# Loading x in eight slices ahead of the weights and splitting it on two engines, in the head of an eight-core encoder step

## The chip, the cores and the metric

The kernel runs on the 8 cores of one Trainium2 chip. Core c owns 64 of the 512 prompt frames and works on a 512-frame window that ends with them (core 0 also carries the 32 sample frames). The time is that of the slowest core, in device microseconds. Every core runs the same program: TensorE (PE) multiplies, VectorE (DVE), ScalarE (ACT) and GpSimd (POOL) prepare and drain, SyncE (SP) issues the weight loads. Each engine works through its own list in order and waits on semaphores.

## The reference, cut to what matters

One layer of a hybrid encoder; the change touches the first norm and the first matmul of the first feed-forward, and the load of the recurrent state that the token mixing needs far later.

```python
def rmsnorm(x, g):
    y = x * lax.rsqrt(jnp.mean(x * x, axis=-1, keepdims=True) + EPS)
    return y * g
def half_swiglu(x, norm_g, w_in, w_out):             # d_model 1024, d_ff 2816
    h = rmsnorm(x, norm_g)
    gate, up = jnp.split(h @ w_in, 2, axis=-1)
    return x + 0.5 * ((jax.nn.silu(gate) * up) @ w_out)
def macaron_layer(x, ffn1, mix, ffn2, state_gla, cache_k, cache_v):
    x = half_swiglu(x, *ffn1)
    x, ... = token_mixing(x, *mix, state_gla, cache_k, cache_v)
    return half_swiglu(x, *ffn2), ...                # all of it in float32
```

## The kernel before, in words

Activations lie transposed: `xT` is 128 partitions x 8 k-tiles x 512 frames. Float32 precision is made of three matmuls: every operand is split into a high part (rounded to `fp32r`) and a low part (the rest), and a product is high x high + low x high + high x low. For the weights, ACT forms the high part `wH` in `split` (L854) and POOL the low part `wL` (L574; DVE takes every second unit of later stages, L1009). For the activations, DVE forms both in `split_in` (L1015 `hH` = x times gain, L1016 `hL` = x times gain minus `hH`). The factor 1/rms of the norm is applied only when a result leaves PSUM, so the matmuls can start before it is known.

Weights come in units of 128 x 1024 floats (512 KB), each loaded by one DMA of SP into one of four `raw` slots (L551). Unit u's slot is loaded again when the low part of the unit before it in that slot is done. In the first feed-forward, unit 2j holds the gate columns and unit 2j+1 the up columns of block j. `full_block` (L595) waits for a unit's low part and does 8 k-tiles x 3 = 24 matmuls into one bank of a ring of five. `first_blocks` (L645) is an exception for units 0 and 1: it goes k by k as x arrives, high x high and low x high for both units, and then does the 16 high x low matmuls.

The order of work is written out by hand in `STEPS`, and each engine walks the list. What matters here:
- **SP** issues: vec, unit 0, x tiles 0-1, unit 1, x tiles 2-3, 4-5, 6-7, units 2 and 3, and then the units for which a slot has to come free.
- **ACT** (L868 to L885): split of units 0 and 1, two DMAs of its own queue (the constant table, the recurrent state `state_s`), the squares of x (L860) for the norm, with the split of unit 2 among them. Then it walks `STEPS`, of which the first is `("NM", 0)`: it waits for the sum of squares (`norm_bank`) and makes 1/rms with Ln and Exp (L865, L866). Only the step after that, `("F1I", (0, 0))`, splits unit 3: `AHEAD` is 3, so `SPLITS_AT[0]` is `[3]`.
- **DVE** (L1048 to L1055): `split_in` for the 8 k-tiles, the sum of the squares (L1022), then the steps; the first drain (L1113) needs 1/rms.
- **PE**: `first_blocks`, then `norm(0)` (L638: a matmul of ones with the sum of squares), then the block of unit 2, that of unit 3, and so on.

Far later, at the step `("RS", 0)` after the first feed-forward, ACT issues the small loads for the mixing on its own DMA queue (L920 to L925: `gup`, `cvc`, twice the cached keys into `kst_s`, `gla_row`). DVE waits for the first four of them (`s_mixin`, L1166) before it builds the keys (`kst_o`, `kst_s`), and PE before the first gate block (L729).

Of the kernel before, what the change touches and what calls it, by code (L numbers as in the profile page):

```python
# [30 lines left out]
P = 128  # L31
# [254 lines left out]
def build(nc, a, outs):  # L286
# [4 lines left out]
    with ExitStack() as ctx:  # L291
# [143 lines left out]

        s_const = sem("s_const")
        s_vec = sem("s_vec")
        s_x = [sem(f"s_x{i}") for i in range(KD // 2)]
        s_raw = [sem(f"s_raw{i}") for i in range(RAW + sum(RAW_GROWN))]
        s_wH = sem("s_wH")  # L440
        s_low_pool = sem("s_low_pool")
# [6 lines left out]
        s_gla_row = sem("s_gla_row")  # L448
        s_fin_row = sem("s_fin_row")
        s_h = sem("s_h")  # L450
        s_sq = sem("s_sq")
        s_nrm = sem("s_nrm")
        s_acc = sem("s_acc")
# [6 lines left out]
        s_hid = sem("s_hid")  # L460
        s_hO = sem("s_hO")
        s_mixin = sem("s_mixin")
        s_kst = sem("s_kst")
        s_sp = sem("s_sp")
        s_gb = sem("s_gb")
# [62 lines left out]
        @block.sync  # L528
        def _(sp):
            def load(u):  # L530
                s, prev, _ = RAW_SLOT[u]
                n = unit_cols(u)
                if u < 2 * KF:
                    src = w_f1i[u]
                elif u < U_MIX:
                    k, part = divmod(u - 2 * KF, len(FO_SPLIT))
                    c0 = FO_SPLIT[part][0] * P
                    src = w_f1o[k][:, c0:c0 + n]
                elif u < U_F2I:
                    src = w_mix[u - U_MIX]  # L540
                else:
                    src = w_f2[u - U_F2I]
                if prev is not None:

                    sp.wait_ge(*parted(prev))
                elif s >= RAW:


                    grown = [i for i in range(len(RAW_GROWN)) if s >= RAW + sum(RAW_GROWN[:i])][-1]
                    sp.wait_ge(*emptied(*FREED_BY[grown]))  # L550
                sp.dma_start(raw[s][:, 0:n], src).then_inc(s_raw[s], 16)  # L551

            sp.dma_start(vec[:, :], vectors).then_inc(s_vec, 16)
            for i in range(KD // 2):
                if i < 2:
                    load(i)
                sp.dma_start(xT[:, 2 * i:2 * i + 2, :], x_in[:, 2 * i:2 * i + 2, :]).then_inc(s_x[i], 16)
            for u in range(2, N_UNITS):
                load(u)

            for q in range(NB):
                sp.wait_ge(s_y, q + 1)
                sp.dma_start(o_y[:, q * BC:(q + 1) * BC], xt[:, q * BC:(q + 1) * BC]).then_inc(s_out, 16)
            sp.wait_ge(s_out, 16 * (8 + NB))
# [13 lines left out]
        def _(pe):  # L578
# [66 lines left out]
            def first_blocks():  # L645

                for k in range(KD):
                    pe.wait_ge(s_h, k + 1)
                    for u in range(2):
                        if k == 0:  # L650
                            pe.wait_ge(s_wH, u + 1)
                        high = parts(u)[0][:, k * P:(k + 1) * P]
                        mm(banks[u][:, :], high, hH[:, k], start=(k == 0), stop=False)
                        mm(banks[u][:, :], high, hL[:, k], start=False, stop=False)

                for u in range(2):
                    pe.wait_ge(*parted(u))
                    for k in range(KD):
                        m = mm(banks[u][:, :], parts(u)[1][:, k * P:(k + 1) * P], hH[:, k], start=False,
                               stop=(k == KD - 1))  # L660
                    m.then_inc(s_unit, 1)
                pe.wait_ge(s_const, 32)
                norm(0)

            for kind, name, units, b in STEPS:
                if kind == "F1I":
                    if name == (0, 0):
                        first_blocks()
                    elif name != (0, 1):
                        full_block(b, units, hH, hL)  # L670
                elif kind == "F1O":
                    full_block(b, units, hidH, hidL, FO_SPLIT, (s_hid, 0))
                elif kind == "NM":
# [96 lines left out]
                elif kind == "PR":  # L770

                    keys, rest = attention_shape(name)
                    pe.wait_ge(s_pr, name + 1)
                    out = bank_free(b)
                    for g in range(SKV):
                        for i, n in enumerate((WIN, rest)):
                            m = pe.transpose(out[0:n, (2 * g + i) * P:(2 * g + i + 1) * P],
                                             probs[:, name % 2, g, i * WIN:i * WIN + n], ident)
                    m.then_inc(s_att, 1)
                elif kind == "AV":  # L780

                    keys, rest = attention_shape(name)
                    pe.wait_ge(*emptied("PR", name))
                    pe.wait_ge(*emptied("VK", 0))
                    v = (vkeys[:, 0], vkeys[:, 1]) if name < STEPS_O else (cvc, vkeys[:, 2])
                    out = bank_free(b)
                    for g in range(SKV):
                        for i, n in enumerate((WIN, rest)):
                            m = mm(out[:, g * SHD:(g + 1) * SHD], pts[0:n, name % 2, g, i, :],
                                   v[i][0:n, g * SHD:(g + 1) * SHD], start=(i == 0), stop=(i == 1))  # L790
                    m.then_inc(s_att, 1)
                elif kind == "OT":

                    pe.wait_ge(*emptied("AV", name))
                    pe.transpose(bank_free(b)[:, 0:P], otok[:, :], ident).then_inc(s_att, 1)
                elif kind == "DG":

                    pe.wait_ge(s_gx, 1)
                    out = bank_free(b)
                    for h in range(GH):  # L800
                        m = mm(out[0:NO, h * NO:(h + 1) * NO], kg[:, h], qg[:, h])
                    m.then_inc(s_att, 1)
                elif kind == "KT":

                    out = bank_free(b)
                    for h in range(GH):
                        m = pe.transpose(out[0:NO, h * P:(h + 1) * P], kdo[:, h], ident)
                    m.then_inc(s_att, 1)
                elif kind == "LV":

                    out = bank_free(b)
                    for i, f in enumerate(LEVELS):
                        n = level_tokens(f)
                        late = halves(lev[:, i, :, 0:n], f, 1)[:, name]
                        m = mm(out[0:NO, i * (NO // 2):i * (NO // 2) + n // 2], lev[:, i, name, :], late)
                    m.then_inc(s_att, 1)
                elif kind == "OX":

                    pe.wait_ge(s_A, name + 1)
                    pe.wait_ge(*emptied("KT", 0))  # L820
                    pe.wait_ge(*emptied("VT", 2 * name + 1, 2))
                    pe.wait_ge(*emptied("PS", name))
                    v = gvo[0:NO, name * GDV:(name + 1) * GDV]
                    out = bank_free(b)
                    mm(out[0:NO, 0:GDV], A[0:NO, name, :], v, stop=False)
                    mm(out[0:NO, 0:GDV], qebo[:, name], state_o[:, name], start=False, stop=False)
                    mm(out[0:NO, 0:GDV], qebs[:, name], state_s[:, name], start=False)
                    out = bank_free(b + 1)
                    mm(out[:, 0:GDV], kdTo[0:NO, name], v)
                    mm(out[:, GDV:2 * GDV], kdTs[0:NO, name], v).then_inc(s_att, 1)  # L830

        @block.scalar
        def _(act):
# [31 lines left out]
                link(act.activation(rstd[:, :], norm_bank[:, :], ACT.Ln, scale=1.0 / D, bias=eps))  # L865
                act.activation(rstd[:, :], rstd[:, :], ACT.Exp, scale=-0.5).then_inc(s_rstd, 1)  # L866

            split(0)  # L868
            split(1)
            act.dma_start(tab[:, :], table).then_inc(s_const, 16)  # L870
            act.dma_start(state_s[:, :, :], state_in).then_inc(s_const, 16)
            for k in range(KD):
                act.wait_ge(s_x[k // 2], 16)
                square(0, k)
                if k == KD - 3:
                    for u in range(2, AHEAD):
                        split(u)
            for kind, name, units, b in STEPS:
                for u in units:
                    for v in SPLITS_AT[u]:  # L880
# [35 lines left out]
                elif kind == "RS":  # L916
# [2 lines left out]
                    act.wait_ge(s_unit, U_MIX)  # L919
                    act.dma_start(gup[:, :], gate_up).then_inc(s_mixin, 16)  # L920
                    act.dma_start(cvc[:, :], cache_v).then_inc(s_mixin, 16)
                    for g in range(SKV):
                        rows = slice(g * SHD, (g + 1) * SHD)
                        act.dma_start(kst_s[rows, g, 0:WIN], cache_kT[rows, :]).then_inc(s_mixin, 16)
# [59 lines left out]
        def _(dve):  # L984
# [62 lines left out]

            dve.wait_ge(s_vec, 16)  # L1048
            for k in range(KD):
                dve.wait_ge(s_x[k // 2], 16)  # L1050
                split_in(k, G_FFN1)
            for k in range(1, KD):
                add_squares(0, k)
            link(dve.tensor_scalar(negsink, sink, -1.0, None, ALU.mult))
            dve.wait_ge(s_const, 32)  # L1055

            for kind, name, units, b in STEPS:
                for u in units:
# [430 lines left out]
```

## Time and profile before

| | us |
|---|---|
| median of 3 runs | 819.59 |
| the three runs | 765.83, 819.59, 822.14 |
| profiled execution: span of its slowest core (core 6); no other time of it is given | 770.8 |
| spans of the other seven cores | 758.9 to 765.4 |
| PE busy on core 6 | 711.1 |
| head: start of the block of unit 2 on core 6 | 31.12 |

The profile is one execution on core 6 unless another core is named. Times in it count from the core's first instruction.

### The profile page before, as it was taken

Reading aid. Unit: us, or ns where it says so; the run is one execution under the profiler, and the core shown is the slowest. Engines: PE = TensorE matmul, PEld = TensorE weight load, DVE = VectorE, ACT = ScalarE, POOL = GpSimd, SP = SyncE. Lnnn points to the kernel's source line nnn. Section 1 sums busy time; section 2 is a strip of 40 time slices with the busy share of each in tenths; the row PEclk is TensorE's granted clock in tenths of the full one; section 3 lists DMA queues with packets and bytes.
Section 4 is the critical chain, followed back from the end, with each engine's and each line's share of the span. In section 5 each row is a group of like instructions: output and inputs, shape, how many; then the busy total and the mean of one; then the engine's idle time right before and its main releaser. Section 6 shows DMA issues by size and latency. Waiting matters only on the chain.

```text
span 770.8 us, 8207 instructions; the slowest of 8 cores (758.9 to 770.8 us)
## 1 busy us (share of the span) xinstructions
PE 711.1 (92%) x3059; PEld 534.5 (69%) x3059; DVE 480.2 (62%) x609; ACT 283.4 (37%) x346; POOL 405.3 (53%) x155
## 2 busy tenths in 40 slices
PE   3899999999999999999999988798999687899996
PEld 2688888888888888888886656576777465555554
DVE  4685545654554431112156779898735899999995
ACT  2522122222212232222224334353244445767663
POOL 2264444453444434444436645343444765899995
PEclk9889999999999999999999989999989989999998
DMA  8343232322333233333334534332572996799980
GB/s 243 118 137 110 86 104 84 109 82 86 105 91 95 75 103 95 94 87 100 97 107 132 183 131 142 110 101 97 180 251 82 298 345 222 222 302 317 319 286 21
DMA packets 33079, 114.71 MB, mean 149 GB/s; under 512 B 4352, under 2 KB 4960, under 8 KB 33040
## 3 DMA queue, kind: packets, MB, share of 16 engines
q1 hardware_dynamic: 31040, 111.05, 44.9%
q10 hardware_dynamic: 2000, 3.13, 1.2%
q8 instruction: 25, 0.41, 0.2%
q14 instruction: 14, 0.11, 0.0%
HBM read 112.56 MB, written 1.70 MB: 148 GB/s over the span
## 4 chain that ended last, share of the span: by engine, by line
PE 63%; DVE 25%; issue 6%; ACT 2%; DMA 1%; POOL 1%; ACTq 0%; POOLq 0%; SPq 0%; DVEq 0%
PE bank L580 61%; DVE wL L1009 9%; DMA xT<-x 1%; DVE gb L1216 1%; POOL wL L574 1%; ACT wH L854 1%; DVE small L1267 1%; DVE sqsum L1022 1%; DVE kdec L1222 1%; DVE hH L1015 1%; DVE hidt L1136 1%; DVE small L1257 1%; DVE hL L1016 0%; DVE fs L1134 0%; DVE hid L1029 0%
## 5 line engine op out<-in xcount | busy, mean ns | idle before, releaser
L574 POOL TENSOR_TENSOR wL<-raw,wH 128x1024 fp32r<-128x1024 f32 (+1 forms) x151 | 405.1, 2696 | 357.0 <-ACT wH L854 357.0
L854 ACT ACTIVATE wH<-raw 128x1024 fp32r<-128x1024 f32 (+1 forms) x209 | 215.5, 1046 | 246.0 <-PE bank L580 234.4
L580 PE MATMUL bank<-hH,wH 128*128 128x512 f32 (+1 forms) x472 | 191.0, 405 | 13.6 <-DVE hL L1016 12.0
L580 PE MATMUL bank<-hL,wH 128*128 128x512 f32 (+1 forms) x472 | 188.0, 398 | 0.0
L580 PE MATMUL bank<-hH,wL 128*128 128x512 f32 (+1 forms) x472 | 184.6, 396 | 0.0
L1009 DVE TENSOR_TENSOR wL<-raw,wH 128x1024 fp32r<-128x1024 f32 x58 | 134.4, 2330 | 22.6 <-ACT wH L854 21.3
L580 PEld LDWEIGHTS bank<-hH,wH 128*128 128x128 f32 x472 | 91.1, 193 | 39.4 <-DVE hL L1016 14.8
L580 PE MATMUL bank<-wH,hO 128*96 128x512 f32 x320 | 108.0, 419 | 4.7 <-DVE wL L1009 2.7
L580 PEld LDWEIGHTS bank<-hL,wH 128*128 128x128 f32 x472 | 91.0, 193 | 21.2 <-issue 0.8
L580 PEld LDWEIGHTS bank<-hH,wL 128*128 128x128 f32 x472 | 90.6, 192 | 21.0
L1116 DVE TENSOR_TENSOR fp<-bank,rstd 128x512 f32<-128x512 f32 x22 | 15.2, 693 | 96.7 <-PE bank L580 96.7
L580 PEld LDWEIGHTS bank<-wH,hO 128*96 128x96 f32 x320 | 49.8, 167 | 33.5 <-issue 9.6
L580 PE MATMUL bank<-hidH,wH 128*128 128x512 f32 x176 | 69.5, 395 | 0.0
L580 PE MATMUL bank<-hidL,wH 128*128 128x512 f32 x176 | 69.5, 395 | 0.0
L580 PE MATMUL bank<-hidH,wL 128*128 128x512 f32 x176 | 69.5, 395 | 0.0
L1126 DVE SCALAR_TENSOR_TENSOR xT<-bank,xT 128x512 f32<-128x512 f32 x8 | 5.5, 692 | 100.8 <-PE bank L580 100.8
L580 PE MATMUL bank<-wL,hO 128*96 128x512 f32 x160 | 64.6, 404 | 0.0
L1120 DVE TENSOR_TENSOR fp<-fs,fp 128x512 f32<-128x512 f32 x22 | 58.6, 2664 | 0.7
L885 ACT ACTIVATE ft<-fg 128x512 f32<-128x512 f32 x22 | 13.9, 632 | 113.7 <-DVE fg L1113 113.7
L580 PEld LDWEIGHTS bank<-hidH,wL 128*128 128x128 f32 x176 | 33.0, 187 | 8.1
L580 PEld LDWEIGHTS bank<-hidL,wH 128*128 128x128 f32 x176 | 33.0, 187 | 8.1
L580 PEld LDWEIGHTS bank<-hidH,wH 128*128 128x128 f32 x176 | 33.0, 187 | 8.0
(226 smaller groups left out, 638.6 us busy)
## 6 DMA issues: line engine op xcount, KB each, us to landing
raw<-mix SPq DMA_DIRECT2D x75, 512.0 KB, 4.4
raw<-f SPq DMA_DIRECT2D x66, 512.0 KB, 5.8
raw<-f1i SPq DMA_DIRECT2D x44, 512.0 KB, 3.5
raw<-f1o SPq DMA_DIRECT2D x16, 448.0 KB, 3.3
raw<-f1o SPq DMA_DIRECT2D x8, 512.0 KB, 3.5
xT<-x SPq DMA_DIRECT2D x4, 512.0 KB, 11.2
tab<-table ACTq DMA_DIRECT2D x1, 626.5 KB, 8.3
state_s<-state ACTq DMA_DIRECT2D x1, 512.0 KB, 11.2
```

The lines of the kernel that those rows point to most:

```text
L574: pool.tensor_tensor(low[:, 0:n], raw[RAW_SLOT[u][0]][:, 0:n], high[:, 0:n].bitcast(F32), ALU.subtract).then_inc(s_low_pool, 1)
L580: return pe.matmul(out, lhsT, rhs, start=start, stop=stop, skip_group_check=True)
L854: act.activation(wH[s][:, 0:n], raw[RAW_SLOT[u][0]][:, 0:n], ACT.Copy).then_inc(s_wH, 1)
L885: act.activation(ft[:, :], fg[:, :], ACT.Tanh, scale=0.5).then_inc(s_tanh, 1)
L1009: dve.tensor_tensor(part[:, 0:n], raw[RAW_SLOT[u][0]][:, 0:n], high[:, 0:n].bitcast(F32), ALU.subtract).then_inc(s_low_dve, 1)
L1015: link(dve.tensor_scalar(hH[:, k], xT[:, k], g, None, ALU.mult))
L1022: dve.tensor_tensor(sqsum[:, :], sqsum[:, :], sqs[:, k % 2, :], ALU.add).then_inc(s_acc, 1)
L1116: empty(dve.tensor_tensor(fp[:, :], out[:, :], rstd[:, :], ALU.mult), b)
L1120: link(dve.tensor_tensor(fp[:, :], fs[:, :], fp[:, :], ALU.mult))
L1136: empty(dve.scalar_tensor_tensor(out=hidt[:, name % 2], in0=out[0:NO, HB:BC], scalar=rs_2, in1=fs[0:NO, 0:HB], op0=ALU.mult, op1=ALU.mult), b)
L1216: link(dve.tensor_tensor_scan(gb[:, name % 2], tab[:, K_RST:K_RST + T], la[:, :], 0.0, ALU.mult, ALU.add))
L1222: dve.tensor_tensor(kdec[:, name % 2, 0:PRE], kdec[:, name % 2, 0:PRE], gk[:, name % 2, 0:PRE], ALU.mult).then_inc(s_kd, 1)
```

## The change

x is loaded in eight DMAs of one k-tile (256 KB) in place of four of two; the first stands ahead of unit 0, the second between units 0 and 1, the other six ahead of units 2 and 3. ACT forms `hH` as each slice arrives (an activation `Copy` with the gain as scale), between the splits of units 0 and 1; DVE is left with `hL`. In `first_blocks` the high x high matmuls of a k-tile wait for `hH` alone, and the low x high ones follow behind a wait for `hL`. `norm(0)` moves on PE from the end of `first_blocks` to the end of the block of unit 2. On ACT the squares move behind all of `hH`, the table's DMA and the split of unit 2. The load of `state_s` moves from the head to the step `("RS", 0)`, between the loads of `cvc` and the cached keys, with a semaphore of its own that PE waits for at `("OX", ...)`.

```diff
-            for i in range(KD // 2):
-                if i < 2:
-                    load(i)
-                sp.dma_start(xT[:, 2 * i:2 * i + 2, :], x_in[:, 2 * i:2 * i + 2, :]).then_inc(s_x[i], 16)
+            for k in range(KD):
+                sp.dma_start(xT[:, k, :], x_in[:, k, :]).then_inc(s_x[k], 16)
+                if k < 2:
+                    load(k)
@@ first_blocks
                 for k in range(KD):
-                    pe.wait_ge(s_h, k + 1)
+                    pe.wait_ge(s_high, k + 1)
                     for u in range(2):
                         if k == 0:
                             pe.wait_ge(s_wH, u + 1)
-                        high = parts(u)[0][:, k * P:(k + 1) * P]
-                        mm(banks[u][:, :], high, hH[:, k], start=(k == 0), stop=False)
-                        mm(banks[u][:, :], high, hL[:, k], start=False, stop=False)
+                        mm(banks[u][:, :], parts(u)[0][:, k * P:(k + 1) * P], hH[:, k], start=(k == 0), stop=False)
+                    pe.wait_ge(s_h, k + 1)
+                    for u in range(2):
+                        mm(banks[u][:, :], parts(u)[0][:, k * P:(k + 1) * P], hL[:, k], start=False, stop=False)
...
-                pe.wait_ge(s_const, 32)
-                norm(0)
@@ PE, step F1I
                     elif name != (0, 1):
                         full_block(b, units, hH, hL)
+                    if name == (1, 0):
+                        pe.wait_ge(s_const, 16)
+                        norm(0)
@@ ACT
-            split(0)
-            split(1)
+            act.wait_ge(s_vec, 16)
+            for k in range(KD):
+                act.wait_ge(s_x[k], 16)
+                act.activation(hH[:, k], xT[:, k], ACT.Copy, scale=vec[:, G_FFN1 + k:G_FFN1 + k + 1]
+                               ).then_inc(s_high, 1)
+                if k < 2:
+                    split(k)
             act.dma_start(tab[:, :], table).then_inc(s_const, 16)
-            act.dma_start(state_s[:, :, :], state_in).then_inc(s_const, 16)
+            for u in range(2, AHEAD):
+                split(u)
             for k in range(KD):
-                act.wait_ge(s_x[k // 2], 16)
                 square(0, k)
-                if k == KD - 3:
-                    for u in range(2, AHEAD):
-                        split(u)
@@ ACT, step RS
                     act.dma_start(cvc[:, :], cache_v).then_inc(s_mixin, 16)
+                    act.dma_start(state_s[:, :, :], state_in).then_inc(s_state, 16)
                     for g in range(SKV):
@@ DVE
             for k in range(KD):
-                dve.wait_ge(s_x[k // 2], 16)
-                split_in(k, G_FFN1)
+                dve.wait_ge(s_high, k + 1)
+                dve.scalar_tensor_tensor(out=hL[:, k], in0=xT[:, k], scalar=vec[:, G_FFN1 + k:G_FFN1 + k + 1],
+                                         in1=hH[:, k].bitcast(F32), op0=ALU.mult, op1=ALU.subtract
+                                         ).then_inc(s_h, 1)
```

## Rows read from the trace of the kernel before

**Rows 1.** Page of core 6, its first line.
```profile
span 770.8 us, 8207 instructions; the slowest of 8 cores (758.9 to 770.8 us)
```

**Rows 2.** Chain of waits of the whole span, longest pieces: start us, us, what.
```profile
2.60 10.58 DMA xT<-x
32.11 366.91 PE bank L580 x1560
```

**Rows 3.** Timeline of core 6: start us, us, engine, line, operation, xcount, [idle before <-releaser].
```profile
6.06 1.06 ACT L854 ACTIVATE wH<-raw 128x1024 fp32r<-128x1024 f32 x1 [4.03 <-DMA raw<-f1i]
...
10.09 0.49 DVE L1015 TENSOR_SCALAR hH<-xT,vec 128x512 fp32r<-128x512 f32 x1 [10.09 <-DMA xT<-x]
...
11.88 1.06 ACT L854 ACTIVATE wH<-raw 128x1024 fp32r<-128x1024 f32 x1 [4.76 <-DMA raw<-f1i]
...
12.99 0.80 PE L580 MATMUL bank<-hH,wH 128*128 128x512 f32 x1 [0.35 <-ACT wH L854]
13.01 2.38 POOL L574 TENSOR_TENSOR wL<-raw,wH 128x1024 fp32r<-128x1024 f32 x1 [3.48 <-ACT wH L854]
...
13.21 2.47 DVE L1015 TENSOR_SCALAR hH<-xT,vec 128x512 fp32r<-128x512 f32 x1 [0.67 <-DMA xT<-x]
13.36 1.14 ACT L860 ACTIVATE sqs<-xT 128x512 f32<-128x512 f32 x2
...
14.01 0.63 PE L580 MATMUL bank<-hH,wH 128*128 128x512 f32 x1
...
14.44 0.63 PE L580 MATMUL bank<-hL,wH 128*128 128x512 f32 x1
...
16.52 0.50 PE L580 MATMUL bank<-hH,wH 128*128 128x512 f32 x1 [0.60 <-DVE hL L1016]
...
23.47 4.17 PE L580 MATMUL bank<-hH,wL 128*128 128x512 f32 x16
...
30.06 2.04 PE L580 MATMUL norm_bank<-sqsum,tab 128*128 128x512 f32 x2 [2.42 <-DVE sqsum L1022]
...
38.62 0.43 PE L580 MATMUL bank<-hH,wH 128*128 128x512 f32 x1
```

**Rows 4.** Timeline of core 0, PE and ACT between 29 and 37 us.
```profile
29.31 1.10 PE L580 MATMUL norm_bank<-sqsum,tab 128*128 128x512 f32 x2 [2.68 <-DVE sqsum L1022]
...
32.98 1.04 ACT L854 ACTIVATE wH<-raw 128x1024 fp32r<-128x1024 f32 x1
...
36.56 0.50 PE L580 MATMUL bank<-hH,wH 128*128 128x512 f32 x1 [0.57 <-POOL wL L574]
```

**Rows 5.** All instructions of two lines of core 6: ns min/median/max, first and last start us.
```profile
L1016 DVE SCALAR_TENSOR_TENSOR hL<-xT,vec,hH x16: 750/752/754, 10.6 to 394.8; 128x512 fp32r<-128x512 f32 x16
...
L1118 DVE SCALAR_TENSOR_TENSOR fs<-ft,fg x22: 691/693/2304, 36.4 to 271.1; 128x512 f32<-128x512 f32 x22
```

**Rows 6.** Chain of waits, 395 to 450 us: start us, us, what.
```profile
406.94 0.58 DVE kst_o L1000
...
419.08 5.85 PE bank L580 x24
...
448.10 7.83 PE bank L580 x24
```

**Rows 7.** Stretches: busy us by engine, granted clock, DMA share, GB/s; core 6, then core 0.
```profile
404.00:406.00 2.00, 2.00 (x20) 1.95 (x19) 1.93 (x6) 2.00 (x3) 1.19 (x1) 1.00 0.24 51
...
28.00:32.00 4.00, 2.69 (x10) 1.93 (x11) 1.30 (x3) 1.54 (x2) 0.00 (x0) 1.00 0.42 131
```

**Rows 8.** DMAs of core 6: KB each, median us to landing; last, the issue on the timeline.
```profile
raw<-mix SPq DMA_DIRECT2D x75, 512.0 KB, 4.4
...
state_s<-state ACTq DMA_DIRECT2D x1, 512.0 KB, 11.2
...
kst_s<-ck_t ACTq DMA_DIRECT2D x2, 32.0 KB, 2.2
...
401.73 1.19 ACTq L924 DMA_DIRECT2D kst_s<-ck_t  x2
```

More of the change, by code:

```diff
@@ L437, in build @@
         s_vec = sem("s_vec")
-        s_x = [sem(f"s_x{i}") for i in range(KD // 2)]
+        s_x = [sem(f"s_x{i}") for i in range(KD)]
         s_raw = [sem(f"s_raw{i}") for i in range(RAW + sum(RAW_GROWN))]
@@ L450, in build @@
         s_h = sem("s_h")
+        s_high = sem("s_high")
         s_sq = sem("s_sq")
@@ L462, in build @@
         s_mixin = sem("s_mixin")
+        s_state = sem("s_state")
         s_kst = sem("s_kst")
@@ L822, in _ @@
                     pe.wait_ge(*emptied("PS", name))
+                    pe.wait_ge(s_state, 16)
                     v = gvo[0:NO, name * GDV:(name + 1) * GDV]
@@ L1054, in _ @@
             link(dve.tensor_scalar(negsink, sink, -1.0, None, ALU.mult))
-            dve.wait_ge(s_const, 32)
+            dve.wait_ge(s_const, 16)
             for kind, name, units, b in STEPS:
```

## The prediction

> **What bounds the kernel now.** I read the page's first line, the chain of waits, the timeline of the first 40 us, the chain around 400 us. Core 6 is the slowest of the profiled execution, 770.8 us [rows 1]. The chain begins with the DMA of x tiles 2-3, which lands at 13.18, and from 32.11 on it is one piece of PE work, 1560 matmuls in 366.91 us, 0.235 us each [rows 2]: 42 blocks, the second projection and the first block of the mixing, with no wait in between. So whatever moves the start of this piece moves the end by as much, and nothing else in the feed-forward can. The question is the head alone.
>
> The head on core 6 [rows 3]: unit 0 lands at 6.06, x tiles 0-1 at 10.09, unit 1 at 11.88. Its split ends at 12.94, and at 12.99 PE does its first matmul for unit 1; from there it works densely. DVE needs both parts of each k-tile; one `hH` takes 2.47 us in place of 0.49 because POOL's low part of unit 1 began 0.2 us earlier and ended at 15.39. DVE then paces PE until the 16 high x low matmuls, 23.47 to 27.64. Then PE waits for the sum of squares, starts the norm at 30.06 and the block of unit 2 after it. The block of unit 3 begins at 38.62.
>
> On core 0 the row to see is the stall of 0.57 us before that same block: it waits for the low part of unit 3 [rows 4]. ACT splits unit 3 only after 1/rms, so from the start of the norm there is a fixed chain to the block of unit 3: norm matmul, Ln, table load, Exp, split at 32.98, POOL, PE at 36.56. That is 36.56 - 29.31 = 7.25 us, now almost covered by the block of unit 2, which stands between the norm and it: 24 x 0.235 = 5.64 us [rows 2].
>
> **The change, part by part.**
>
> *x in slices, the high part on ACT.* The bytes ahead of unit 1 are the same 1.5 MB (x0, unit 0, x1, unit 1), so unit 1 lands at 11.88 as before and PE's dense work begins at 12.99 as before [rows 3]. x0 lands before 6.06, which only starts unit 0's first matmul early. Four more DMAs on SP cost nothing: slices 2 to 7 queue behind 1.5 MB. ACT makes a 512-column pass in 0.57 us (two in 1.14 [rows 3]): from 12.94 that is `hH` of slices 2 to 7 by about 17, the last at its landing. The table's issue, the split of unit 2 (about 19) and the squares follow, all before PE needs them at 31.
>
> *The low part on DVE.* The trace has 16 `hL`, all 0.75 us [rows 5]; none meets a POOL pass already running, so the lower bound is 0.75. The upper is a like operation that does: `fs`, 0.69 alone, 2.30 beside POOL [rows 5]. I take one blocked `hL`: slice 2's begins at 13.5 and is held to 15.39, as `hH` was, and ends near 16.1; the rest follow at 0.75, the last at 19.8.
> By the Trainium skill (SBUF — State Buffer, section "SBUF: two separate sides") a DVE operation with two SBUF inputs and a GpSimd one exclude each other for a whole instruction; the `fs` row agrees, the `hL` rows neither way. By the rule POOL's pass for unit 2, near 19, may hold one more `hL` for 2.4 us, which would put the last at 22 and PE 0.7 later; without it there is no second block.
>
> *The first pass.* From 12.99 at the slow pace, 0.43 a matmul (14.01 to 14.44 [rows 3]): seven matmuls finish k-tiles 0 and 1 at 16.1. Granted clock is full by 16.52 today and I keep that. Six k-tiles of four at 0.235 are 5.64: 21.8; sixteen low ones 3.76: 25.5, against 27.64. **Gain 2.1 us**; 1.5 if the low ones take 4.17 as now, near zero if the clock rises one slow stretch later.
>
> *The norm moved behind unit 2.* PE no longer waits for the squares (2.42 us [rows 3]) and goes straight to the block of unit 2, whose low part is ready near 21.5: 25.5 + 5.64 = 31.1. The norm starts there, against 30.06. But the split of unit 3 still stands on ACT behind 1/rms, and now nothing stands on PE between the norm and the block of unit 3. So PE idles 7.25 - 1.10 = 6.1 us, and that block starts at 31.1 + 7.25 = 38.4, against 38.62. **Net -0.2 us** on core 6; everything the head saved is waited away. On core 0 the first pass gains about 1.5 us by the same steps, the norm starts at 30.75 against 29.31, and the block of unit 3 1.4 us later. Queued behind ACT's wait for the norm are the split of unit 3, the tanh and units 4 and 5; SP's later loads wait for their slots.
>
> *The clock after the idle stretch.* After the 3.5 us pause before 447.2 a 24-matmul block takes 7.83 us where another takes 5.85 [rows 6]: 2.0 us lost at the lower of the two clock levels. After core 0's pause of 2.68 us before the norm the granted clock stayed 1.00 [rows 4, 7]: the lower bound is 0. Core 6's restart before the norm falls today into the covered 8.5 us, so it costs nothing to save. A 6.1 us pause is nearer the 3.5 us one: **+2.0**, at most about 2.9 with what precedes the block.
>
> *The state load moved.* At the head it frees 512 KB nobody on the chain waited for: 0. Later it stands on ACT's queue ahead of the cached keys, issued at 401.73 and landing 2.2 us later [rows 8]; DVE takes them at 406.94, and that step is on the chain [rows 6], so the slack is about 2.5 us. Behind 512 KB the keys would land when a load of that size does: 4.4 us (a mixing unit) to 11.2 (the state itself in the crowded head) [rows 8], plus 0.5 for the issue. At 404 to 406 the DMA engines are 0.24 busy [rows 7], nearer the quiet end: 406.6, **0 us**, at most 6.5.
> By the Trainium skill (DMA: Bandwidth & Descriptors, section "Queues, rings and completion order") one engine's DMAs are consumed in ring order, so the keys do wait for the state; no run here shows a small load behind a large one on this queue. Without the rule the keys land at 404.5 as now, also 0.
>
> **Sum.** Core 6: -0.2 + 2.0 = +1.8; core 0: +1.4 + 2.0 = +3.4. I take **+2.5 us**, bounds -2 and +10. The profiled span, 770.8, is 48.8 under the median shown: the three runs lie at two levels, 765.83 and about 820, and the profile is of the lower. With the span and the lowest run averaged, 768.3, the forecast is 771, 766 to 776; an execution at the upper level would give about 822.
>
> **Rivals.**
> 1. *The gain holds.* The first pass ends 2 us earlier and the pause costs no clock, as after core 0's pause: -0.2 to -2, about 767. For: [rows 7]. Against: 6.1 us is over twice that pause, and core 0 would lose by the later norm. 0.18.
> 2. *Slower by the keys.* If the state's landing takes over 4.7 us, DVE waits, the drain after it, ACT's stores, the split and POOL behind it: up to 6.5 more, +9, about 777. It decides from the point where the keys land after 406.94. For: that step is on the chain. Against: idle DMA engines. 0.10.
> 3. *The change doesn't do what it says.* Slices of half the row length move slower, or the clock rises late, and the first pass ends at 27.6 as before: norm at 33.3, block of unit 3 at 40.5, +1.9 + 2.0, about 772. For: all depends on a landing at 11.88 that the slices don't improve. 0.12.
>
> **How the numbers follow.** Forecast 0.60; rivals as given. All four are within 2% (15.4 us, about what can be told from no change); none is near it. Nothing in the head could win 15 us, since only 18 us of it lie behind unit 1's landing. I leave 0.04 for over 2% faster and 0.05 for slower, for a granted clock that differs over the 366.91 us piece; within 2%: 0.91. The range takes 762 (765.83 - 2, and some spread) as its lower end and the upper level, 822 and 3 us of spread, as its upper, since two of the three times shown stand there.
>
> **What would show it.** Right: PE's first dense matmul near 13; the low matmuls ending near 25.5; norm near 31; then a PE wait of about 6 us on the low part of unit 3, and a block of over 7 us behind it. Wrong: no PE wait after the norm, a first pass that ends under 24, DVE waiting for the cached keys, or a start of the block of unit 3 away from 38 to 41.

## The result, and the profile after

The changed kernel is **slower by half a per cent**: the ratio to the kernel before, on the same chip, is 1.0049 with a 95% interval of 1.0033 to 1.0064, about +3.8 us on 767.4. The medians of all 20 runs of each are 767.4 us before and 771.79 after. Runs in a slower state, such as the 819.59 and 822.14 us at the head of this document, count in the medians but in no ratio here, so 771.79 beside the 819.59 shown there is no gain.

The profiled execution of after took 770.64 us. Its page, first line, and the shares of its chain of waits by engine:

```profile
span 768.8 us, 8211 instructions; the slowest of 8 cores (763.0 to 768.8 us)
...
PE 66%; DVE 21%; issue 5%; ACT 2%; DMA 2%; POOL 1%; ACTq 1%; POOLq 0%; SPq 0%; DVEq 0%
```

The slowest core is now core 0. The head on its timeline (start us, us, engine, line, operation, count, [idle before <- releaser]), the answer to [rows 3] and [rows 4]:

```profile
6.79 1.28 ACT L876 ACT_TABLE_LOAD   x1 [6.79 <-DMA xT<-x]
8.08 0.72 ACT L876 ACTIVATE hH<-xT,vec 128x512 fp32r<-128x512 f32 x1
...
12.62 1.06 ACT L859 ACTIVATE wH<-raw 128x1024 fp32r<-128x1024 f32 x1 [1.15 <-DMA raw<-f1i]
...
13.73 0.80 PE L582 MATMUL bank<-hH,wH 128*128 128x512 f32 x1 [2.98 <-ACT wH L859]
13.76 2.38 POOL L576 TENSOR_TENSOR wL<-raw,wH 128x1024 fp32r<-128x1024 f32 x1 [1.49 <-ACT wH L859]
14.33 5.67 DVE L1059 SCALAR_TENSOR_TENSOR hL<-xT,vec,hH 128x512 fp32r<-128x512 f32 x6 [1.51 <-ACT hH L876]
...
22.42 3.90 PE L582 MATMUL bank<-hH,wL 128*128 128x512 f32 x16
...
31.75 1.02 PE L582 MATMUL norm_bank<-sqsum,tab 128*128 128x512 f32 x2
32.81 0.69 ACT L870 ACTIVATE rstd<-norm_bank,tab 128x512 f32<-128x512 f32 x1 [5.10 <-PE norm_bank L582]
...
35.35 1.04 ACT L859 ACTIVATE wH<-raw 128x1024 fp32r<-128x1024 f32 x1
36.47 7.92 POOL L576 TENSOR_TENSOR wL<-raw,wH 128x1024 fp32r<-128x1024 f32 x3 [14.19 <-ACT wH L859]
38.88 0.80 PE L582 MATMUL bank<-hH,wH 128*128 128x512 f32 x1 [6.10 <-POOL wL L576]
```

The reader is to see three things. The first pass ends at 26.3 and the block of unit 2 runs on without a pause to the norm at 31.75: the wait for the sum of squares, 2.42 us on core 6 and 2.68 on core 0 before, is gone. In its place stands the 6.10 us in the last row, a wait for POOL. And the two rows above it say why POOL is late: ACT reached the split of unit 3 only at 35.35, behind 1/rms. All eight cores show this wait of 6.1 us.

What the pause cost afterwards, in stretches of core 0 (busy us of PE, PEld, DVE, ACT, POOL; then the granted TensorE clock, the DMA share and GB/s), beside [rows 7]:

```profile
32.00:37.00 5.00, 0.78 (x2) 0.00 (x0) 1.32 (x2) 4.16 (x6) 0.54 (x1) 1.00 0.00 0
37.00:44.00 7.00, 5.12 (x12) 4.08 (x13) 6.88 (x4) 1.89 (x2) 7.00 (x3) 0.51 0.37 97
44.00:60.00 16.00, 16.00 (x70) 12.86 (x70) 11.78 (x11) 5.17 (x6) 8.41 (x5) 1.00 0.35 122
```

PE stands still for six microseconds, and from its first matmul after that to 44 the clock is at the lower level (0.51): 12 matmuls in 5.12 us, 0.43 each, where 0.235 is the full pace.

The chain of waits of core 0, pieces from the head to the mixing (start us, us, what), beside [rows 2] and [rows 6]:

```profile
13.73 18.18 PE bank L582 x71
...
36.47 2.37 POOL wL L576
38.88 360.99 PE bank L582 x1536
...
403.65 4.91 DMA kst_s<-ck_t
...
408.66 2.34 DVE kst_o L1008
```

The unbroken PE piece starts at 38.88 in place of 32.11 (core 6 in [rows 2]), with 24 matmuls fewer in it, and the cached keys have come onto the chain: DVE waited 0.90 us for them before the last row. It did so, by 0.8 to 1.3 us, on five of the eight cores.

**A ledger over all eight cores.** One core does not carry a half per cent, so the same four points were read off the timelines of each core and averaged. "Unit 5" is two blocks behind unit 3; "2nd norm" is the next norm, at the end of the feed-forward; the last column is the ratio's difference on 767.4 us. The kernels e1 to e18 are those of the next section.

| kernel | unit 2 | unit 3 | unit 5 | 2nd norm | 2nd norm against before | time against before |
|---|---|---|---|---|---|---|
| before | 29.84 | 37.20 | 48.63 | 396.26 | | |
| after | 25.70 | 38.42 | 52.09 | 399.43 | +3.2 | +3.8 |
| e3 norm only | 28.02 | 40.84 | 54.30 | 401.64 | +5.4 | +5.8 |
| e2 norm back | 27.19 | 33.91 | 45.21 | 392.55 | -3.7 | -2.9 |
| e4 busy wait | 25.85 | 38.63 | 49.93 | 397.27 | +1.0 | +1.2 |
| e1 unit 3 early | 26.18 | 32.24 | 47.87 | 395.21 | -1.1 | -1.2 |
| e10 units 3, 4 early | 25.18 | 31.23 | 42.83 | 390.16 | -6.1 | -5.3 |
| e11 the same, state at head | 25.26 | 31.31 | 42.91 | 390.25 | -6.0 | -6.0 |

Read along the row of after: 4.1 us ahead at unit 2, 1.2 behind at unit 3, 3.5 behind at unit 5. The change saves 4.1 us, the stretch with the pause takes 5.4 more than before, and the restart another 2.2.

### The profile page after: what moved, and what is told of

Same layout as the page of the kernel before. It is cut to its first block, busy times and chain, and to the rows that moved or that the text cites. A ratio compares the mean times of both kernels' runs of the same rounds, so it can differ in the third digit from the quotient of the medians.

```text
span 768.8 us, 8211 instructions; the slowest of 8 cores (763.0 to 768.8 us)
## 1 busy us (share of the span) xinstructions
PE 707.4 (92%) x3059; PEld 534.3 (70%) x3059; DVE 469.0 (61%) x601; ACT 288.8 (38%) x354; POOL 405.4 (53%) x155
## 4 chain that ended last, share of the span: by engine, by line
PE 66%; DVE 21%; issue 5%; ACT 2%; DMA 2%; POOL 1%; ACTq 1%; POOLq 0%; SPq 0%; DVEq 0%
PE bank L582 65%; DVE wL L1017 7%; POOL wL L576 1%; ACT wH L859 1%; DMA raw<-f1i 1%; DVE gb L1226 1%; DVE small L1277 1%; DMA kst_s<-ck_t 1%; DVE kdec L1232 1%; DVE mB L1215 1%; DVE hidt L1146 1%; PE bank L637 1%; DVE small L1267 0%; DVE fs L1144 0%; POOLq L291 0%
## 5 line engine op out<-in xcount | busy, mean ns | idle before, releaser
L582 PE MATMUL bank<-hH,wH 128*128 128x512 f32 (+1 forms) x472 | 188.0, 401 | 20.1 <-ACT wH L859 13.0
L582 PE MATMUL bank<-hL,wH 128*128 128x512 f32 (+1 forms) x472 | 185.9, 397 | 0.0
L1017 DVE TENSOR_TENSOR wL<-raw,wH 128x1024 fp32r<-128x1024 f32 x58 | 129.1, 2237 | 22.9 <-ACT wH L859 21.7
L582 PEld LDWEIGHTS bank<-hH,wH 128*128 128x128 f32 x472 | 90.6, 192 | 43.6 <-issue 11.7
L1130 DVE TENSOR_TENSOR fp<-fs,fp 128x512 f32<-128x512 f32 x22 | 60.6, 2755 | 0.8
```

The lines of the kernel that those rows point to most:

```text
L582: return pe.matmul(out, lhsT, rhs, start=start, stop=stop, skip_group_check=True)
L1017: dve.tensor_tensor(part[:, 0:n], raw[RAW_SLOT[u][0]][:, 0:n], high[:, 0:n].bitcast(F32), ALU.subtract).then_inc(s_low_dve, 1)
L1130: link(dve.tensor_tensor(fp[:, :], fs[:, :], fp[:, :], ALU.mult))
```

## The experiments

**Undo the move of the norm, or do it alone.** e2 is the changed kernel with one edit:

```diff
                     m.then_inc(s_unit, 1)
+                pe.wait_ge(s_const, 16)
+                norm(0)
...
-                    if name == (1, 0):
-                        pe.wait_ge(s_const, 16)
-                        norm(0)
```

> The changed kernel with norm(0) back at the end of the first pass, all else as changed. Stall theory: PE waits about 1 to 1.5 us for the squares, then the norm near 27.5; the block of unit 2 again covers the chain to unit 3, which begins near 34.7 (27.5 + 7.25) with a wait under 2 us and no slow stretch; 765 to 766, ratio 0.996 to 0.999. Rival (landing, state load): the loss stays, ratio 1.003 to 1.005.

Measured: 765.01 us, ratio 0.9962 (0.9936 to 0.9987). PE on core 0:

```profile
22.40 3.90 PE L582 MATMUL bank<-hH,wL 128*128 128x512 f32 x16
...
27.13 1.10 PE L582 MATMUL norm_bank<-sqsum,tab 128*128 128x512 f32 x2 [0.83 <-DVE sqsum L1029]
...
34.38 0.50 PE L582 MATMUL bank<-hH,wH 128*128 128x512 f32 x1 [0.58 <-POOL wL L576]
```

The first pass ends where it does in after (26.3), the wait for the squares is down from 2.68 us [rows 4] to 0.83 because they too are ready earlier, and the wait before unit 3 is 0.58 as in [rows 4]. So the rest of the change is worth 2.9 us, and the move of the norm turns that into a loss. e3 is the other half, the kernel before with the norm moved and nothing else:

```diff
-                pe.wait_ge(s_const, 32)
-                norm(0)
...
+                    if name == (1, 0):
+                        pe.wait_ge(s_const, 32)
+                        norm(0)
```

> The kernel before with only norm(0) moved behind the block of unit 2. Stall theory: the stall of 6.1 us appears without any other part of the change; norm near 26.6 + 5.6 = 32.2, block of unit 3 near 39.4 against 36.6 to 38.6, slow stretch of about 5 us behind it; 771 to 773, ratio 1.004 to 1.007. Rival: moving the norm saves the wait for the squares, ratio 0.996 to 1.000.

Measured: 773.45 us, 1.0075 (1.0050 to 1.0100), +5.8 us. PE on core 0:

```profile
27.95 0.50 PE L580 MATMUL bank<-hH,wH 128*128 128x512 f32 x1 [1.33 <-POOL wL L574]
...
33.64 1.02 PE L580 MATMUL norm_bank<-sqsum,tab 128*128 128x512 f32 x2
...
40.77 0.79 PE L580 MATMUL bank<-hH,wH 128*128 128x512 f32 x1 [6.10 <-POOL wL L574]
```

The same 6.10 us, without a slice of x changed, and a wait that was not expected: the block of unit 2, no longer behind the norm, comes before its own low part is ready, 1.33 us here and 1.1 us on the mean of the cores. This half is +5.8 us and the other -2.9: +2.9 together, against +3.8 for the whole, within the intervals (about 2 us to either side for each half), so the halves are not shown to add exactly.

**What the clock takes.** e4 keeps PE at work through the wait with 24 matmuls whose result nobody reads:

```diff
                         norm(0)
+                        for i in range(24):
+                            mm(banks[RING + 1][:, :], hH[:, 0, 0:P], hH[:, i % KD])
```

> The changed kernel with 24 matmuls of no use into a spare PSUM bank behind the norm, 5.6 us that end before the low part of unit 3 is there. It prices the restart at the lower clock by itself: if that costs what the trace shows (38.9 to 44.0 at 1.2 in place of 2.4 GHz, 2.6 us), the block of unit 3 still begins near 38.9 but takes 5.6 us, and the kernel is 2 to 3 us under the changed one, ratio 1.001 to 1.002. Rival (the wait alone costs, the clock's loss is made up later): the same as the changed kernel, ratio 1.004 to 1.006.

Measured: 770.53 us, 1.0016 (0.9994 to 1.0038). PE on core 0, and the stretch of 37 to 44 us as above:

```profile
32.30 6.05 PE L582 MATMUL bank<-hH 128*128 128x512 f32 x24
39.03 0.50 PE L582 MATMUL bank<-hH,wH 128*128 128x512 f32 x1 [0.67 <-POOL wL L576]
```
```profile
37.00:44.00 7.00, 6.33 (x27) 4.82 (x27) 6.88 (x4) 1.99 (x3) 7.00 (x3) 1.00 0.41 109
```

The block of unit 3 begins as late as in after (39.03 against 38.88), but the clock stays at 1.00, and seven microseconds hold 27 matmuls in place of 12. From unit 3 to unit 5 the ledger has 11.30 us here and 13.67 in after: the restart costs 2.4 us.

**Take the split out from behind 1/rms.** e1 issues ACT's split of unit 3 ahead of the wait for the norm; e10 those of units 3 and 4:

```diff
                 square(0, k)
+            split(AHEAD)
+            split(AHEAD + 1)          # e10 alone
             for kind, name, units, b in STEPS:
...
                     for v in SPLITS_AT[u]:
-                        split(v)
+                        if v > AHEAD + 1:      # e1: v != AHEAD
+                            split(v)
```

> The changed kernel with one edit: ACT splits unit 3 right after the squares, ahead of its wait for the norm. Stall theory (PE's 6.1 us wait for the low part of unit 3, and the restart at the lower clock after it, are the whole loss): no wait after the norm, block of unit 3 begins right behind the norm near 33 in place of 38.9, no slow stretch behind it; 8 to 9 us under the changed kernel, about 763 where the kernel before has 767.4, ratio to it 0.993 to 0.996. Rival (late landing of unit 1 or the later state load is the loss): at most 1 us gained, ratio 1.003 to 1.005.

> The changed kernel with units 3 and 4 both split ahead of the wait for the norm. With unit 3 alone PE then waited 2.4 us for unit 4, split behind the first tanh. Stall theory: no wait of PE between the norm and 60 us, no slow stretch; block of unit 4 near 39 (norm 32 + 1.1 + 5.6), second norm near 391.5 against 395.6 before and 399.9 changed; 762 to 764, ratio 0.993 to 0.996. Rival: another wait takes its place (unit 5, or a bank not yet drained), ratio over 0.997.

e1 measured 768.43 us, 0.9985 (0.9956 to 1.0014): 4.9 us under after by the ratios, of the 8 to 9 that I expected. PE, POOL and ACT on core 0 say why:

```profile
36.94 0.63 ACT L894 ACTIVATE ft<-fg 128x512 f32<-128x512 f32 x1 [0.93 <-DVE fg L1125]
37.48 1.99 ACT L859 ACTIVATE wH<-raw 128x1024 fp32r<-128x1024 f32 x2
```
```profile
38.60 5.23 POOL L576 TENSOR_TENSOR wL<-raw,wH 128x1024 fp32r<-128x1024 f32 x2 [9.35 <-ACT wH L859]
```
```profile
41.36 0.50 PE L582 MATMUL bank<-hH,wH 128*128 128x512 f32 x1 [2.44 <-POOL wL L576]
```

The stall moved on by one block. Unit 4's split stands behind 1/rms and, in ACT's order, behind the first tanh as well, which waits for DVE's drain; the block of unit 3 covers 5.64 us of a chain of about 9, and PE waits 2.44 us and then restarts slowly (15.6 us from unit 3 to unit 5). I had followed the stall one unit far, and not asked what was late next.

e10 measured 761.38 us, 0.9931 (0.9907 to 0.9955), faster than both kernels, just below the 762 to 764 that I expected, and no other wait took the place of the one removed. A stretch of core 0 that holds the norm, and its chain:

```profile
30.00:40.00 10.00, 10.00 (x43) 7.72 (x42) 5.43 (x6) 4.18 (x5) 4.78 (x2) 1.00 0.35 107
```
```profile
12.27 18.38 PE bank L582 x71
...
31.51 358.38 PE bank L582 x1536
```

PE is busy for all of 30 to 40 us, at full clock, and between the two pieces of the chain lies only the norm itself.

**Is it the early split alone?** e8 puts the early split of unit 3 into the kernel before, whose norm stands ahead of unit 2:

> The kernel before with one edit: unit 3 is split right after the squares, ahead of the wait for the norm. The fixed chain of 7.25 us from the norm to unit 3 is then gone. If it cost the kernel before only what the trace shows (a wait of 0.57 us on two of eight cores), the wait is gone and the time 0 to 0.6 us lower, ratio 0.999 to 1.000. Rival (the chain was a bound on all cores): 1 to 2 us lower.

Measured: ratio 1.0046 (1.0022 to 1.0070), 3.5 us slower, which I had not expected. POOL, DVE and PE on core 0:

```profile
25.46 5.12 POOL L574 TENSOR_TENSOR wL<-raw,wH 128x1024 fp32r<-128x1024 f32 x2 [10.88 <-ACT wH L854]
```
```profile
26.00 5.12 DVE L1024 TENSOR_TENSOR sqsum<-sqsum,sqs 128x512 f32<-128x512 f32 x2 [0.78 <-ACT sqs L860]
```
```profile
31.27 1.96 PE L580 MATMUL norm_bank<-sqsum,tab 128*128 128x512 f32 x2 [4.71 <-DVE sqsum L1024]
```

In the kernel before, the same two sums on core 0 were:

```profile
26.07 3.10 DVE L1022 TENSOR_TENSOR sqsum<-sqsum,sqs 128x512 f32<-128x512 f32 x2 [0.78 <-ACT sqs L860]
```

POOL's second pass now follows its first at once, and DVE's last two sums of squares take 5.12 us instead of 3.10: they wait out POOL. PE waits 4.71 us for the norm in place of 2.68, and the block of unit 2 starts 2.8 us later on the mean. The rule of the Trainium skill (SBUF — State Buffer, section "SBUF: two separate sides") that a DVE operation with two SBUF inputs and a GpSimd one shut each other out for a whole instruction agrees with these rows. So in the kernel before the early split does not pay by itself, and after shows that the moved norm does not pay without it. Whether it would pay in e2, with the rest of the change and the norm in its old place, was not run.

**How x arrives.** e6 loads x in pairs as before; e18 keeps the eight slices and only puts unit 0 ahead of x0 and unit 1 behind x1:

```diff
-            for k in range(KD):                       # e6
-                sp.dma_start(xT[:, k, :], x_in[:, k, :]).then_inc(s_x[k], 16)
-                if k < 2:
-                    load(k)
+            for i in range(KD // 2):
+                if i < 2:
+                    load(i)
+                sp.dma_start(xT[:, 2 * i:2 * i + 2, :], x_in[:, 2 * i:2 * i + 2, :]).then_inc(s_x[2 * i], 16)
...
             for k in range(KD):                       # e18
+                if k in (0, 2):
+                    load(k // 2)
                 sp.dma_start(xT[:, k, :], x_in[:, k, :]).then_inc(s_x[k], 16)
-                if k < 2:
-                    load(k)
```

> The changed kernel with x loaded again in four DMAs of two k-tiles, in the order of before (unit 0, x 0-1, unit 1, x 2-3, ...); the rest as changed. If the slices or their order delay unit 1 (changed kernel: landed at 9.4 to 12.6, mean 11.5; before 8.2 to 11.9, mean 10.3), unit 1 lands near 10.5 on the mean, the norm begins about 1 us earlier (30.5 in place of 31.4) and the kernel is about 1 us under the changed one, ratio 1.003 to 1.005. Rival (the cores' contention at the head sets it, whatever the slices): mean landing 11 to 12, ratio 1.004 to 1.007.

> The changed kernel with the eight slices in the order of before: unit 0, x0, x1, unit 1, x2 to x7. Tells row length from order in the landing of unit 1 (mean 11.5 changed, 10.4 with pairs in the order of before). If the 2 KB rows of the slices are slower than the 4 KB rows of pairs: unit 1 lands at 11 to 11.5 here too, as 1.5 MB stand up to it either way. If the order did it: 10.4. The time: the first pass ends within 0.5 us of the changed kernel's 25.9, ratio 1.003 to 1.006, unless ACT's first high part, which stands ahead of the split of unit 0 and now comes later, delays both splits as with pairs (28.2, ratio 1.007).

Measured: 773.11 us and 1.0077 (1.0058 to 1.0096) for e6, 774.12 and 1.0076 (1.0048 to 1.0104) for e18. In both the mean landing of unit 1 is early (10.4 us), and still the first pass ends late, at 28.2 and 27.4 on the mean against 25.9 in after. POOL, DVE and PE of e6 on core 0:

```profile
12.81 5.16 POOL L576 TENSOR_TENSOR wL<-raw,wH 128x1024 fp32r<-128x1024 f32 x2 [12.37 <-ACT wH L859]
```
```profile
13.38 10.59 DVE L1059 SCALAR_TENSOR_TENSOR hL<-xT,vec,hH 128x512 fp32r<-128x512 f32 x7 [0.72 <-ACT hH L876]
...
18.99 2.43 POOL L576 TENSOR_TENSOR wL<-raw,wH 128x1024 fp32r<-128x1024 f32 x1 [1.02 <-ACT wH L859]
```
```profile
22.03 0.74 PE L582 MATMUL bank<-hL,wH 128*128 128x512 f32 x2 [1.33 <-DVE hL L1059]
25.40 3.90 PE L582 MATMUL bank<-hH,wL 128*128 128x512 f32 x16
```

ACT now has the first `hH` ahead of the split of unit 0. In e6 that `hH` waits for a pair of x (its table load begins at 9.77), so the splits of units 0 and 1 come back to back (11.69 and 13.25), POOL's first two passes run as one piece from 12.81 to 17.97, its pass for unit 2 follows at 18.99, and each of the three holds one `hL`: the seven need 10.59 us where 7 x 0.75 = 5.3 would do. PE waits for them, last 1.33 us behind the third pass. e18's first `hH` waits for x0 behind unit 0 in the same way. The two theories of e6 did not have this; the last clause of e18's expectation did, once e6 had shown it, and the ratio comes near the 1.007 that it names. The small slice at the very front is there to keep the split of unit 0, and so POOL's first pass, ahead of the low parts.

e16 tries the opposite with e10's early splits, both weight units ahead of x1:

```diff
-                if k < 2:
-                    load(k)
+                if k == 0:
+                    load(0)
+                    load(1)
```

> The version with units 3 and 4 split early, and unit 1 loaded ahead of x slice 1: 1.25 MB up to unit 1's end in place of 1.5. If the landing of unit 1 sets the first pass, it lands about 0.9 us earlier (mean near 10.2 in place of 10.9 to 11.5) and the first pass ends about as much earlier (mean near 24.6 in place of 25.3), ratio 0.991 to 0.993. Rival (DVE's low parts behind POOL's passes set it): first pass end within 0.3 us of 25.3.

Measured: 765.19 us, 0.9956 (0.9935 to 0.9978). Unit 1 lands at 9.7 us on the mean, the earliest of all, and the first pass ends at 26.7, later than e10's 25.3. Neither side forecast that. ACT on core 0, where unit 1 had landed at 9.92:

```profile
11.59 0.72 ACT L877 ACTIVATE hH<-xT,vec 128x512 fp32r<-128x512 f32 x1 [1.87 <-DMA xT<-x]
12.22 1.04 ACT L860 ACTIVATE wH<-raw 128x1024 fp32r<-128x1024 f32 x1
```

The split of unit 1 stands in ACT's list behind the `hH` of slice 1, and slice 1 now lands at 11.5 on the mean (9.5 in e10). So unit 1 lay there unsplit, and the run does not tell what an early unit 1 is worth to an ACT that may split it at once.

**The state load.** e5, e11 and e17 are after, e10 and e16 with the state loaded in the head again:

```diff
             act.dma_start(tab[:, :], table).then_inc(s_const, 16)
+            act.dma_start(state_s[:, :, :], state_in).then_inc(s_state, 16)
...
-                    act.dma_start(state_s[:, :, :], state_in).then_inc(s_state, 16)
```

> The changed kernel with the load of the state back at the head, on ACT's queue behind the table. Tells whether the state ahead of the cached keys costs: in the changed kernel the keys land 4.9 us after their issue in place of 2 to 3, and DVE waits 0.8 to 1.3 us for them on six of eight cores, on the chain. Theory that the wait is paid in full: no wait of DVE for the keys, 1 us under the changed kernel, ratio to before 1.002 to 1.004. Rival (given back by the DVE copy behind it, 0.16 in place of 2.37 us): no difference, 1.004 to 1.006. The head is not to change by more than 0.3 us.

> The version with units 3 and 4 split ahead of the wait for the norm, and the state's load back at the head. From the second norm to DVE's key copies the mean over the cores was 7.95 us with the state at the head and 8.1 to 8.6 with it moved, and to the second gate block 25.8 against 26.2 to 26.6. If the state costs there what that says: 7.95 and 25.8 again, 0.4 us under the version with the state moved, ratio 0.991 to 0.994. Rival (at the head it delays the squares or unit 2): second norm later than 391.

> Units 3 and 4 split early, unit 1 ahead of x slice 1, the state's load at the head. If both effects add: second norm near 389.5, 25.8 from there to the second gate block, ratio 0.990 to 0.993. Rival (neither is there): 0.993 as with the early splits alone.

Measured: e5 770.61 us, 1.0035 (1.0017 to 1.0054); e11 761.86, 0.9922 (0.9899 to 0.9946); e17 763.24, 0.9937 (0.9913 to 0.9961). Each is below its partner, by 1.1, 0.7 and 1.5 us, and in none do the intervals part. The traces are clearer: from the second norm to DVE's first key copy it takes 7.95 us on the mean in before, e5, e11 and e17 alike, and 8.58, 8.09 and 8.34 in after, e10 and e16; to the second gate block 25.7 to 25.8 against 26.1 to 26.4. The move costs 0.3 to 0.6 us by that: neither the 1 us of e5's theory nor its rival's nothing (0.5 us of e5's gain stand at the second norm already, before the keys). e17's second norm came at 391.6 and not at 389.5, so of its two effects only the state's is there. e11 has the lowest ratio of all runs; the page of its profiled execution:

```profile
span 759.9 us, 8211 instructions; the slowest of 8 cores (753.0 to 759.9 us)
```

## Why the prediction was right or wrong

**The mechanism held; the first pass's gain, which the sum has at 2.1 us, was 1.0, and the bound of what can be told was wrong.** I forecast +2.5 us on a level of 768.3 and took all cases for "within 2% (15.4 us, about what can be told from no change)"; +3.8 (+2.5 to +4.9) was measured, and no change lies outside that. The median of after, 771.79, lies 0.8 from the forecast 771, partly by luck, since 768.3 was high by 0.9 as a level. The 2% was wrong: the intervals of these runs reach 1.2 to 2.2 us to either side. The right reading of my own sum was "slower, by a little".

- *Unit 1 at 11.88 as before, dense work at 12.99.* This failed, and with it the next step. It held on core 6, from which it was read, and not on core 0, nor on the mean. The split of unit 1, which starts as soon as unit 1 lands, on core 0 before and on core 6 after (core 6 before is in [rows 3], core 0 after is shown above at 12.62):

```profile
9.55 1.06 ACT L854 ACTIVATE wH<-raw 128x1024 fp32r<-128x1024 f32 x1 [1.81 <-DMA raw<-f1i]
```
```profile
11.82 1.06 ACT L859 ACTIVATE wH<-raw 128x1024 fp32r<-128x1024 f32 x1 [1.06 <-DMA raw<-f1i]
```

  On the mean of the cores unit 1 landed at 10.3 us in the profile of before and at 11.5 in that of after: +1.2, not 0. Over all profiles it landed at 11.2 in the seven runs with x0 in front and unit 1 behind x1 (10.9 to 11.7), and at 10.7 in the five with unit 0 in front (10.3 to 11.3), behind the same 1.5 MB. These ranges overlap, so the delay is 1.2 us in this pair of profiles and half a microsecond over all; that the change brings it is likely rather than shown, and why it should come from the order stays open.
- *The first pass ends 2.1 (1.5) us earlier.* **This is the term that failed:** the end came 1.0 us earlier on the mean (25.9 against 26.8; 1.3 between the mean of before, e3 and e8 and that of the seven), 1.2 on core 6 and 0.3 on core 0. From the landing of unit 1 to the end I worked out 13.6 us. Core 0 kept that (13.7) and lost its gain by a landing 3.1 us later. On core 6 the landing was as before and the pass took 14.7, since the slow pace, which I had over by 16.52, lasted to about 18; near zero "if the clock rises one slow stretch later" was the right warning. Matmuls of core 6 of after, in pairs, a pair in 0.86 us and then in 0.46 by their starts:

```profile
16.93 1.05 PE L582 MATMUL bank<-hL,wH 128*128 128x512 f32 x2
...
18.40 0.62 PE L582 MATMUL bank<-hL,wH 128*128 128x512 f32 x2
```

  On the mean it took 14.4 us from the landing, against 16.5 in before (14.5 against 16.2 over the two groups). The first `hL` behind POOL was held as forecast, six of them in 5.67 us on core 0, where 6 x 0.75 = 4.5 would have been the free time. The second block that the prediction allowed did not come there, since the last `hL` had begun before POOL's pass for unit 2. On core 4 it came, near the price forecast: its last `hL` took 2.90 us and ended at 22.2, and PE waited 0.45 us for it. The row of core 4:

```profile
11.65 10.60 DVE L1059 SCALAR_TENSOR_TENSOR hL<-xT,vec,hH 128x512 fp32r<-128x512 f32 x7 [0.73 <-ACT hH L876]
```

- *Norm behind unit 2, 6.1 us of waiting, unit 3 at 38.4, net -0.2.* Right in mechanism and place: 6.10 us on all cores, 38.42 on the mean. From the end of the first pass to unit 3 the move costs 2.2 us on the mean (10.4 in before, 12.6 in after), where the sum for core 6 has 1.9. So the net on the mean is -1.0 + 2.2 = +1.2 in place of -2.1 + 1.9 = -0.2; core 6 itself moved by +0.4 (38.62 to 39.04), core 0 by +2.3 (36.56 to 38.88) where I had +1.4. The start at 38.62 that I compared with was late, 1.4 us behind the mean: 0.9 of it was there when the norm began (30.06 against 29.17), and the rest came behind it, at a low clock, which core 6 shared with five others. One microsecond behind the wait for the squares in the kernel before, on core 6, core 3 and core 0:

```profile
30.00:31.00 1.00, 0.94 (x1) 0.50 (x2) 0.12 (x1) 0.00 (x0) 0.00 (x0) 0.50 0.74 270
```
```profile
30.00:31.00 1.00, 1.00 (x3) 0.48 (x3) 0.00 (x0) 0.00 (x0) 0.00 (x0) 0.50 0.87 340
```
```profile
30.00:31.00 1.00, 1.00 (x5) 0.63 (x5) 0.00 (x0) 0.56 (x1) 0.00 (x0) 1.00 0.96 393
```

  From the start of the norm to unit 3 it takes 7.25 us on cores 0 and 1, which kept the full clock, and 8.07 to 8.75 on the six that did not: core 0's pause without a loss of clock [rows 4, 7] was the exception. I took the slowest core of one execution for the kernel; with eight cores that do the same work, a step is better costed on all of them.
- *The clock, +2.0.* Right, slightly small: 2.2 from the ledger (13.67 us from unit 3 to unit 5 against 11.43), 2.4 against e4.
- *State ahead of the keys, 0.* Mis-sized, by 0.3 to 0.6 us. I counted from the first of the two key loads, at 401.73; the second is issued 0.57 us behind it, the row for core 0 being

```profile
403.08 1.18 ACTq L932 DMA_DIRECT2D kst_s<-ck_t  x2
```

  and the 512 KB took 5.3 us to land on the mean, not 4.4. So the keys were there 8.4 us after the second norm, where the sum has 7.6 (406.63 less 398.99) and DVE wants them at 7.95. On core 0 they were late by 0.90 us, on core 6 they were in time. Part of the loss came back at once: on core 0 one copy in the pair behind the wait takes over 2 us in both kernels (`kst_s` before, `kst_o` after), and the pair took 2.44 us in place of 2.89. The ring order of the Trainium skill (DMA: Bandwidth & Descriptors, section "Queues, rings and completion order") agrees with these landings in that the keys took 4.2 and 4.6 us on the mean behind the state against 2.3 and 2.5 without it; the first key load was nevertheless complete before the state on every core, the second 0.4 us behind it.

Summed again by the cores' means: +1.2 at unit 3 and +2.2 for the restart, of which +3.2 is left at the second norm, and +0.3 for the keys: 3.5 in all against 3.8 measured.

**The rivals.** The gain did not hold; e2 shows that it would have without the moved norm. The slower case by the keys was real at a tenth of its price. The third rival, a landing of unit 1 that takes the first pass's gain away, was half true: of the 2.1 us, 1.0 was left on the mean and 0.3 on core 0 (26.3 against 26.6), and its 772 lies nearer the measured 771.79 than the forecast's 771.

## What to carry to other kernels

A wait that is taken off one engine by moving a step later can come back through whatever the other engines have in order behind that step. Ask what the step releases, which instructions stand behind it in the program of each engine, and how long a cover is left between it and the first user; here two weight splits had to be issued ahead of the wait, and then -5.3 us (e10) came out of a change that alone cost +3.8. Cost the step on several cores, not on the slowest alone, and ask of every time that is kept from before on how many cores it was read. Continue the question one user further: in e1, removing the first stall uncovered the next.

## What the runs showed of the hardware

- The first activation of after brought a table load of 1.28 us, and it began only when x0 had landed (6.79 to 8.07 on core 0), though nothing in it needs x; in the kernel before the same load began at 0.74 on core 6, long before unit 0 landed. It stands in front of the split of unit 0. No run prices it; on core 0 the split of unit 1 still waited 1.15 us for its landing behind it.
- POOL's weight passes and DVE's two-operand work shut each other out far beyond the one `hL` that I had costed: seven `hL` in 10.59 us beside three passes (core 0 of e6; 10.60 on core 4 of after), two sums in 5.12 beside two (e8).
- A pause of 6.1 us set PE back by 2.2 to 2.4 us at the lower clock on top of itself; with 24 useless matmuls in the pause the two blocks behind it took 11.30 us, nearly their 48 x 0.235 = 11.28.
- After waits of 1.6 to 2.7 us for the squares in the kernel before, six cores went on at the lower clock level (0.50) and two at the full one, and the two had waited 2.68 and 1.61 us: the length of the wait alone does not tell which.
